# Cross attention by heads, the memory's projection inside the sampled softmax, and norms inside their projections

### Which function is being tuned?

```python
mem_h = rmsnorm(mem_prompt, mem_norm_g)
p_mem_k = (mem_h @ xk).reshape(B, n_mem, X_HEADS, X_HEAD_DIM)
p_mem_v = (mem_h @ xv).reshape(B, n_mem, X_HEADS, X_HEAD_DIM)
...
def hybrid_layer(x, mem_k, mem_v, rw_prev, wkv0, kc_past, vc_past, ks_past, vs_past, kw_past, vw_past, pos0, p):
    h = rmsnorm(x, p['norm_mix_g'])
    u = h @ p['w_in']
    o_rw, shift_new, wkv_new = rwkv7_mix(u[..., :RW_COLS], ...)
    ...
    o_nsa = nsa_attend(...)
    o_nsa = rmsnorm(o_nsa, p['nsa_norm_g'])
    x = x + jnp.concatenate([o_rw, o_nsa.astype(o_rw.dtype)], axis=-1) @ p['w_out']
    hx = rmsnorm(x, p['norm_x_g'])
    qx = (hx @ p['xq']).reshape(B, S, X_HEADS, X_HEAD_DIM) * (X_HEAD_DIM ** -0.5)
    pa = jax.nn.softmax(jnp.einsum('bshd,bmhd->bhsm', qx, mem_k).astype(jnp.float32), axis=-1)
    ox = jnp.einsum('bhsm,bmhd->bshd', pa.astype(mem_v.dtype), mem_v).reshape(B, S, X_WIDTH)
    x = x + ox @ p['xo']
    x = x + peer_ffn(rmsnorm(x, p['norm_ffn_g']), p['peer_wq'], p['peer_sub_keys'], p['peer_u'], p['peer_v'])
    return (x, ...)
```

### What was edited?

Three norms and the memory's norm are no longer stages: the projection runs on values that are scaled by the gain alone, the sums of squares run beside it, and each output is multiplied by the reciprocal root when it leaves PSUM. The norm of the sampled attention's output keeps its place, but the first eight chunks of the output projection, which do not need it, run meanwhile. The input projection's first four weight tiles run on the unnormed input; for the later ones the input is normed in place. The memory's key and value projections move into the softmax and value blocks of `nsa_sample`, in pieces between that block's own products, with their weights in slices of 1 MB. In cross attention softmax and products go by heads, and the sampled tokens' products use four column groups of TensorE at once. Weights of following stages are fetched earlier. The part of the experts' table that belongs to the last 136 tokens lies in two pieces of 28 and 100 columns, and each of its picks is two matmuls.

```diff
+AT_UT = KC * T
+HEAD = AT_UT + NCH * T
+TAIL = 16128
+MEMK, MEMV, RING_A = AT_UT, AT_UT + 1024, AT_UT + 2048
+CV, WO = RING_A, (RING_A + 4 * D, 0, D, 10240)
+CK, XG, RT, QX, OX = 0, 8192, 12944, 13472, 14528
...
-                        loads([(con[:, :], d["consts"]), (vec[:, :], d["vecs"]), (hT[:, :, :], d["x"]),
-                               (ptab[:, :], d["page_table"])])
-                        rms(hT, hT, "mix", KC, T, ahead=lambda sp: prime(sp, d["w_in"], ring))
-                        s_state = mix_in(g, hT, ring, uT, cat, rw)
...
-            rms(cat[:, 8:16, :], cat[:, 8:16, :], "nsa", 8, T, ahead=early)
-            project(d["w_out"], cat, xT, KC, ring, residual=True,
-                    ahead=lambda sp: sp.wait_ge(s_mem, 48))
-            memory(g, memk, memv, mT, wk, wv)
-        cross(g, memk, memv, xT, ring)
-        mem_st.close()
-        peer(g, xT, ring)
...
+                    s_state = mix_in(g, hT, ring, uT, cat, rw, ptab)
...
+        tail = sb(top, "tail", [P, TAIL])
+        zone = (head, tail)
+        xT = top.enter_context(nc.sbuf_tensor("xT", [P, KC, T], F32, side="right"))
+        ring = top.enter_context(nc.sbuf_tensor("ring", [P, RING, D], F32, side="right"))
+        out_project(g, zone, xT, ring)
+        q, keys, s_keys = cross(g, zone, xT, ring)
+        experts(g, xT, zone, q, keys, s_keys, ring)
...
-        g.rms(mT, mT, "mem", KC, TP)
...
+                sp.dma_start(g.vec[:, :], d["vecs"]).then_inc(s_vx, 16)
+                sp.dma_start(hT[:, :, :], d["x"]).then_inc(s_vx, 16)
+                sp.dma_start(ring[:, 0, :], d["w_in"][0]).then_inc(landed[0], 16)
+                sp.dma_start(g.con[:, :], d["consts"]).then_inc(s_con, 16)
+                sp.dma_start(ptab[:, :], d["page_table"]).then_inc(s_con, 16)
+                for n in range(1, RING):
+                    sp.dma_start(ring[:, n, :], d["w_in"][n]).then_inc(landed[n], 16)
...
+                for tile in range(2 * RING):
+                    i, n = tile // RING, tile % RING
+                    pe.wait_ge(landed[n], (i + r0) * 16)
+                    pe.wait_ge(drained[n], i + r0)
+                    for c in range(KC):
+                        if tile == 0:
+                            pe.wait_ge(s_xg, c + 1)
+                        if tile == RING:
+                            pe.wait_ge(s_hn, c + 1)
+                        mm = pe.matmul(ps[:, n, 0:T], ring[:, n, c * P:(c + 1) * P], hT[:, c, :],
+                                       start=(c == 0), stop=(c == KC - 1))
+                        if tile == RING - 1 and c < KC - 1:
+                            mm.then_inc(s_free, 1)
+                    mm.then_inc(used[n], 1)
+                    if tile == 0:
+                        pe.wait_ge(s_con, 32)
+                        for c in range(KC):
+                            pe.wait_ge(s_nsq, c + 1)
+                            mm = pe.matmul(ps[:, 7, 0:T], g.ones, squared[c], start=(c == 0), stop=(c == KC - 1))
+                        mm.then_inc(s_nsum, KC)
+
+                with pe.Fori(2, FIRST) as i:
...
+                act.wait_ge(s_vx, 32)
+                for c in range(KC):
+                    act.activation(squared[c], hT[:, c, :], ACT.Square).then_inc(s_nsq, 1)
+                act.wait_ge(s_nsum, KC)
+                act.activation(nrt, ps[:, 7, 0:T], ACT.Sqrt, bias=cst("eps")[:, 0:1], scale=1.0 / D).then_inc(s_nrt, 1)
...
+                dve.wait_ge(s_vx, 32)
+                for c in range(KC):
+                    dve.wait_ge(s_nsq, c + 1)
+                    dve.tensor_scalar(hT[:, c, :], hT[:, c, :], vcol("mix", c), None, ALU.mult).then_inc(s_xg, 1)
+                dve.wait_ge(s_nrt, 1)
+                link(dve, dve.reciprocal(nrr, nrt))
+
+                def first_copy(n):
+                    dve.wait_ge(used[n], r0 + 1)
+                    dve.tensor_tensor(uT[:, n, :], ps[:, n, 0:T], nrr, ALU.mult).then_inc(drained[n], 1)
+
+                for n in range(RING - 1):
+                    first_copy(n)
+                for c in range(KC):
+                    if c < KC - 1:
+                        dve.wait_ge(s_free, c + 1)
+                    else:
+                        dve.wait_ge(used[RING - 1], r0 + 1)
+                    dve.tensor_tensor(hT[:, c, :], hT[:, c, :], nrr, ALU.mult).then_inc(s_hn, 1)
+                first_copy(RING - 1)
...
+    def mem_weights(eng, i):
+        src = d["xk"] if i < 4 else d["xv"]
+        eng.dma_start(slots[i % 2], src[:, :, (i % 4) * P:(i % 4 + 1) * P]).then_inc(s_tile[i % 2], 16)
...
+                    sp.dma_start(mT, d["mem"]).then_inc(s_mem, 16)
...
+                    mem_weights(sp, 0)
+                    sp.dma_start(wk[:, :, :, :], d["win_k"]).then_inc(s_in, 16)
+                    mem_weights(sp, 1)
+                    for m in range(4):
+                        value_pages(sp, 0, m)
+                        value_pages(sp, 2, m)
...
+                @block.gpsimd
+                def _(pool):
+                    for m in range(4):
+                        value_pages(pool, 1, m, landed=s_vq[m])
+                        value_pages(pool, 3, m, landed=s_vq[m])
...
+                    per_sequence(6, 1, lambda b, p: uT[:, C_KS + p, TP + b:TP + b + 1])
+                    pe.wait_ge(s_v, 1)
+                    squares(0, 4)
+                    pe.wait_ge(s_v, 2)
+                    pe.matmul(ps[0:32, 7, 0:NCS], cst("gsum"), W[:, A_C:A_N], start=True, stop=True).then_inc(s_p, 1)
+                    squares(4, KC)
+                    pe.wait_ge(s_tile[0], 16)
+                    pe.wait_ge(s_xg, 8)
+                    mem_key_half(pe, 0, 0)
+                    pe.wait_ge(s_v, 3)
+                    pe.matmul(ps[:, 7, P:P + NBLK], cst("gexp", 32), wk2[:, :], start=True, stop=True).then_inc(s_p, 1)
+                    pe.wait_ge(s_xg, 16)
+                    mem_key_half(pe, 0, 1)
+                    pe.wait_ge(s_new, 1)
+                    per_sequence(5, 512, lambda b, p: wk[:, b, p, :])
+                    pe.wait_ge(s_tile[1], 16)
+                    pe.wait_ge(s_rt, n0 + 1)
+                    mem_key_half(pe, 1, 0)
+                    mem_key_half(pe, 1, 1)
+                    pe.wait_ge(s_tile[0], 32)
+                    pe.wait_ge(s_out, 1)
+                    mem_key_half(pe, 2, 0)
+                    mem_key_half(pe, 2, 1)
...
+                    for k in range(RING):
+                        sp.wait_ge(s_mm, 7 if k == 0 else 8)
+                        sp.dma_start(ring_a[:, k, :], d["w_out"][k]).then_inc(g.landed[k], 16)
+                    sp.wait_ge(s_out, 8)
+                    g.send(sp, [(d["o_memk"], memk), (d["o_memv"], memv)])
...
+                    for i in range(5, 8):
+                        act.wait_ge(s_mm, i - 1)
+                        mem_weights(act, i)
...
-                                if n % 4 == 0:
-                                    if half == 1 and bb == 2:
-                                        pe.wait_ge(s_vq[n // 4], 64)
-                                    else:
-                                        pe.wait_ge(s_vp[bb][n // 4], 64 * (half + 1))
+                                if n % 4 == 0 and bb == 0:
+                                    pe.wait_ge(s_vp[n // 4], 128 + 192 * half)
+                                    pe.wait_ge(s_vq[n // 4], 128 + 64 * half)
...
+                        if half == 0:
+                            pe.wait_ge(s_tile[1], 32)
+                            for c in range(KC):
+                                km = pe.matmul(ps[:, 2, 0:TP], slots[1][:, c, :], mT[:, c, :], start=(c == 0),
+                                               stop=(c == KC - 1))
+                            km.then_inc(s_mm, 1)
+                            pe.wait_ge(s_cp, 8)
+                            pe.matmul(ps[:, 4, 0:1], rrm[0:1, 0:P], ones[0:1, 0:1], start=True, stop=True)
+                            pe.matmul(ps[:, 4, 1:2], rrm[0:1, P:TP], ones[0:1, 0:1], start=True, stop=True
+                                      ).then_inc(s_xg, 1)
+                            for i in range(4, 8):
+                                pe.wait_ge(s_tile[i % 2], 16 * (i // 2 + 1))
+                                if i >= 5:
+                                    pe.wait_ge(s_out, i - 1)
+                                for m in range(2):
+                                    for c in range(KC):
+                                        km = pe.matmul(ps[:, 2 + (i + 1) % 2, m * P:(m + 1) * P],
+                                                       mT[:, c, m * P:(m + 1) * P], slots[i % 2][:, c, :],
+                                                       start=(c == 0), stop=(c == KC - 1))
+                                km.then_inc(s_mm, 1)
...
+def out_project(g, zone, xT, ring):
...
+            for c in range(8):
+                pe.wait_ge(s_sq, c0 + c + 1)
```

(187 more changed lines are left out.)

593 lines of the change are left out of this document (304 added, 289 removed).

### What did one profiled run look like?

One profiled execution on the slowest core, in us unless ns is written; L12 is line 12 of the kernel. 1 busy time (PEld: TensorE's weight loads), 2 busy tenths in 40 slices (PEclk: granted clock), 3 DMA queues, 4 the chain that ended last, 5 costly groups with the idle time before them and its releaser, 6 DMA issues. The chain is left out here.

```text
span 3315.9 us, 48589 instructions
## 1 busy us (share of the span) xinstructions
PE 2931.0 (88%) x19586; PEld 2261.4 (68%) x19586; DVE 833.1 (25%) x2609; ACT 322.4 (10%) x842; POOL 506.4 (15%) x558
## 2 busy tenths in 40 slices
PE   7999988789999737988799999999999999976676
PEld 5886877677544315756689999998888888732223
DVE  1114665456100021012106246001111111122122
ACT  1012000025200000000101211110000000000000
POOL 0000000000000010000000000103333333366664
PEclk9999998758799868998799999999999999987777
DMA  4443320114166457213246787889999999999998
GB/s 171 151 142 124 129 122 1 56 47 133 40 189 192 148 176 284 89 75 141 91 150 229 277 292 276 329 296 374 414 415 414 414 415 410 402 332 365 359 347 285
DMA packets 171037, 770.57 MB, mean 232 GB/s; under 512 B 20577, under 2 KB 39650, under 8 KB 124802
## 3 DMA queue, kind: packets, MB, share of 16 engines
q1 hardware_dynamic: 85874, 479.97, 39.1%
q0 software_dynamic: 76944, 281.05, 22.2%
q10 hardware_dynamic: 8064, 7.34, 0.7%
HBM read 758.81 MB, written 17.85 MB: 234 GB/s over the span
## 5 line engine op out<-in xcount | busy, mean ns | idle before, releaser
L1885 POOL DMA_INDIRECT zone<-in_peer_v,rows x528 | 496.5, 940 | 1555.6 <-DVE rows L2142 883.8
L1925 PEld LDWEIGHTS ps<-xT,ring 128*128 128x128 f32 x4096 | 483.3, 190 | 54.0 <-issue 54.0
L1925 PE MATMUL ps<-xT,ring 128*128 128x136 f32 x4096 | 504.1, 281 | 0.2 <-issue 0.2
L1898 PE MATMUL ps<-xT,ring 128*128 128x128 f32 x4096 | 462.8, 276 | 6.2 <-issue 5.2
L1898 PEld LDWEIGHTS ps<-xT,ring 128*128 128x128 f32 x4096 | 461.4, 193 | 7.4 <-issue 6.3
L1965 PE MATMUL ps<-zone,W 128*32 128x512 f32 x2112 | 311.9, 722 | 64.1 <-DMA zone<-in_peer_v,rows 56.0
L1319 PE MATMUL ps<-pages,uT 128*128 128x512 f32 x512 | 227.4, 600 | 0.8 <-PEq L1125 0.8
L1965 PEld LDWEIGHTS ps<-zone,W 128*32 128x32 f32 x2112 | 63.5, 124 | 230.6 <-issue 137.8
L473 PE MATMUL ps<-hT,ring_in 128*128 128x264 f32 x896 | 202.0, 389 | 10.1 <-PEq L196 10.1
L473 PEld LDWEIGHTS ps<-hT,ring_in 128*128 128x128 f32 x896 | 171.8, 192 | 40.3 <-issue 10.5
L2168 DVE TENSOR_SCALAR hot<-ps,con 128x512 f32<-128x512 f32 x66 | 49.5, 750 | 589.9 <-remote 289.5
(11 more groups left out here) (453 smaller groups left out, 2678.7 us busy)
## 6 DMA issues: line engine op xcount, KB each, us to landing
ring<-in_peer_u SPq DMA_DIRECT2D x256, 1024.0 KB
ring_in<-in_w_in SPq DMA_DIRECT2D x48, 1024.0 KB
pages<-in_k_pages SPq DMA_DIRECT2D x128, 384.0 KB, 3.7
ring<-in_w_out SPq DMA_DIRECT2D x16, 1024.0 KB
ring<-in_peer_wq SPq DMA_DIRECT2D x16, 1024.0 KB
zone<-in_peer_v,rows POOLq DMA_INDIRECT x528
o_win<-in_win SPq DMA_DIRECT2D x2, 4088.0 KB
vpages<-in_slc_v ACTq DMA_DIRECT2D x56, 128.0 KB, 3.3
```

What stands on the lines that cost most here:

```text
L1885: pool.indirect_dma_start(out=bufs[u % BUFS][:, c, :], out_offset=None, in_=table, in_offset=bass.IndirectOffsetOnAxis(ap=rows[:, t:t + 1] ...
L1898: mm = pe.matmul(ps[:, k, 0:P], ring[:, k, c * P:(c + 1) * P], hf[:, c, 0:P], start=(c == 0), stop=(c == KC - 1))
L1925: mm = pe.matmul(ps[:, j % 2, 0:TB], ring[:, k, c * P:(c + 1) * P], hf[:, c, P:T], start=(c == 0), stop=(c == KC - 1))
```

### What were the times without the change?

| what | value |
|---|---|
| time, median of 3 runs | 3315.36 us (3311.45 to 3315.43) |
| the profiled execution, its own time | 3317.54 us |
| its span | 3315.9 us |
| mean granted clock of TensorE | 0.906 of full speed |
| TensorE, matmuls | 2931.0 us busy, 88% |
| VectorE | 833.1 us, 25% |
| ScalarE | 322.4 us, 10% |
| GpSimd | 506.4 us, 15% |
| read from HBM, written | 758.81 MB, 17.85 MB |

### What did the forecast say?

Ahead of the experts TensorE was taken to set the pace, standing behind norms and barriers between projections. Terms 16 + 70 + 15 + 22 + 13 + 25 + 5 - 8 = 158 us saved, less a little for new waits, gave 3165 us, range 3125 to 3205.

### Did it help?

The kernel now needs 4.3% less time.

The changed kernel takes 3172.71 us (median of 8 runs, 3161.92 to 3180.46) against 3311.93 us for the kernel before (median of 8, 3306.93 to 3324.44). The ratio is 0.9574, with a 95% interval of 0.9554 to 0.9595: 139.2 us less.

What follows compares the result with a forecast made beforehand.

Steps and rivals of the forecast that it cites:

- That TensorE sets the pace inside the projections, with no gaps: Ahead of the experts: TensorE has no gaps inside projections and stands behind norms and barriers between them; no size given.
- An earlier first projection, 16 us: Input projection: begins near 13 instead of 36.0 us, but has about 7 us of squares inside; 16 us saved.
- The memory's products hidden in sampled attention, 70 us: Memory's 78 us norm and projection move into sampled attention; half the products vanish in the window block; 70 us saved.
- The charge of 8 us: Sampled attention: value tiles, whose weights queue behind the pages, lengthen it; 8 us net taken off the memory's saving.
- Norms ahead of the query and experts' projections, 15 and 22 us: Norm stages of 22.6 and 29.2 us ahead of these projections shrink to 7 us each; 15 and 22 us saved.
- The norm of sampled attention's output, 13 us: Norm after sampled attention, partly covered: 13 us saved, estimated from the two norms ahead of the query and expert projections.
- Cross attention from 55 to 30 us by column groups and pipelined heads: Cross attention, 55 us with 22.8 in one-column products, falls to 30 with four column groups and pipelined heads; 25 saved.
- The experts, 5 us gained and 8 us charged: Experts: an earlier first tile gives about 5 us; last-stretch picks, now two matmuls each, cost only 8 us.
- The strongest way to a slower kernel: Split picks delay freeing gather buffers, memory weights and pages block each other: 170 us more, 3330 us; slower given 0.02.
- an allowance for new waits for weights: Whole kernel: new waits for weights probably eat a little of the 158 us sum, which gives 3165 us.

### Why was the prediction right in size, and which of its steps missed?

**The main cause.** The kernel takes 139.2 us less (3172.71 for 3311.93 us) because TensorE no longer stands behind norms, barriers and the memory's stage between its projections. By one trace of each kernel, four norms moved into projections or partly covered by one, the first of them with the earlier start of the input projection, give 75 us (16.2 + 12.8 + 20.1 + 26.2), the memory's stage 46 us (78.2 us removed, 32.3 us added inside sampled attention), cross attention 23.5 us, and the experts' stretch is 2.7 us longer. Three runs bear on it directly. With one of the norms put back as a stage the kernel took 3190.09 us, 17.4 us more. With most of the memory's products and six of its eight weight loads left out it took 3139.26 us, 33.4 us less, where the whole of that work took 78 us as a stage. With the one-column products put back in cross attention it took 3180.94 us, 8.2 us more. The gains at the input projection, the sampled attention's output and the query projection are read from the traces alone; no run put those norms back.

**That TensorE sets the pace inside the projections, with no gaps: right.** After the change the stretch from the output projection to cross attention is 150.8 us long, with TensorE busy for 150.0 us at full granted clock. In sampled attention it was different, before and after: there the issuing of pages holds TensorE back.

**An earlier first projection, 16 us: right.** The first matmul starts at 12.25 us instead of 36.0 us and the squares' 7.1 us are inside; at the projection's end 16.2 us are left.

**The memory's products hidden in sampled attention, 70 us: this term was mis-sized, 46 us came.** The forecast let half of the products vanish in the block of the window scores, and charged 8 us for the other half beside the value pages. The first part held: from the end of the page scores to the first product of the value part it is 69.1 us before and after, though three key products were added, and with these left out it is 67.8 us. The charge of 8 us is what failed: the value block grew by 32 us, from 48.1 to 80.1 us. The kernel before had there (window, length, busy us of TensorE, its weight loads, VectorE, ScalarE and GpSimd, granted clock, DMA share, GB/s):

```profile
1210.36:1258.43 48.07, 32.59 (x337) 14.33 (x337) 0.69 (x1) 0.00 (x0) 8.65 (x16) 0.70 0.58 175
```

TensorE stood still for only 15.5 of these 48.1 us, and one key product and all value products, 39 us of matmuls in the changed kernel's trace, were put there. The larger part of the miss is a wait of 19.7 us for a slice of weights that ScalarE could start only behind 24 pages. Without that wait the block would be about 60 us, an estimate from the two numbers. With the slices started between the pages TensorE's waits for them fell to 6.7 us, the block took 66.7 us and the kernel 3157.53 us, 15 us less, with the same bytes moved. The forecast had named weights that queue behind pages, but sized them too low.

**A gain in the same place that no term of the forecast counted.** The window scores and the softmax are one block now and could have ended sooner, but SyncE's 32 pages took 63.5 us to issue instead of 47.4 us, because its queue stood for 16 us behind two slices of memory weights. With those slices started by ScalarE the pages took 46.6 us, the block 57.8 us instead of 69.1 us, sampled attention as a whole was 9.4 us shorter, and the kernel took 3162.31 us, 10 us less. The stall itself went along: ScalarE was now held up for 15 us. This order and the one with slices between pages were not run together.

**Norms ahead of the query and experts' projections, 15 and 22 us: right in kind, low in size, 20.1 and 26.2 us came.** The sum took only the norm stage less its squares. With the experts' norm put back the stretch grew by 17.6 of its 26.2 us. Most of the rest is the restart: the old stage let the projection wait 10.1 us behind its last square, with a barrier and all 16 scalings in between, the rebuilt one 3.5 us. Output and query projection also took 3 us less for the same products (115.9 + 28.8 us busy for 117.2 + 30.2 us); in their stretch the granted clock is 1.00, where it was 0.97 and 0.95 in the separate ones that began after a pause.

**The norm of sampled attention's output, 13 us: right,** 12.8 us, by the traces alone.

**Cross attention from 55 to 30 us by column groups and pipelined heads: right in size, 31.8 us, but not for the reason that was put first.** The prediction named the 22.8 us of one-column products. With these put back, cross attention took 36.5 us, only 4.7 us more; the other 18.8 of the 23.5 us come with the rest of the stage's change. The largest piece of that which the traces show is the sampled tokens' scores, which also went to four column groups. TensorE before, then after:

```profile
1533.29 14.00 PE L1673 MATMUL ps<-ck,Q 128*32 128x256 f32 x64
```

```profile
1425.62 3.66 PE L1832 MATMUL ps<-tail,ring 128*32 128x256 f32 x64
```

The same 64 instructions took 3.7 us instead of 14.0 us, both at a granted clock of 1.00. The Trainium skill, "TensorEngine Tiling (Array Packing)", section "Overview", states up to 4 times the speed where one dimension is at most 32; this trace agrees, with 3.8 times. What the pipelined heads alone give, no run shows. What now ends the stage is its loads: TensorE waits 9.6 us for the last one, so the pieces need not add up to the whole.

**The experts, 5 us gained and 8 us charged: the stretch came out 2.7 us longer, but that is within its spread.** The wait for the first expert tile and the key scores ahead of it fell only from 4.8 to 3.7 us, so the 5 us did not come. The picks, split in two, keep TensorE busy for 96.7 us instead of 72.7 us in the last stretch, where the row transfers are busy for 0.94 of the time, and that stretch is about 5 us longer. But from the experts' first product to the end of the span it is 1552.0 us in the kernel before, and 1554.7, 1556.0, 1548.7, 1547.7, 1552.4 and 1551.2 us in the changed kernel and the five kernels made from it, whose experts are all the same. So no cost of the split picks is shown, and no run put the single pick back. The strongest way to a slower kernel, 5 us more for each of 34 groups, did not come.

**Why the total was close in spite of the miss.** The terms summed to 158 us and 139 came. The memory's term was 24 us short, the two norms gave 9 us more than was forecast, and the 3165 us itself lay 8 us above the bare sum, as an allowance for new waits for weights. Such a wait came, at more than twice the allowance (19.7 us); that the norms made up for part of it was luck.

### What carries over to other kernels?

Work moved into another stage's idle time brings its loads along, and these join queues that may be what made the time idle: ask which queue issues them, behind what, and how long each issuing takes, before the bytes are counted. Start such loads between the parts of the long series instead of behind it, and do not put two transfers in many small pieces, one after the other, into a queue that has a series to issue next. When a slow form is replaced by a fast one, look for the load that lands next; here 22.7 us of one-column products became 8.4 us, and the stage gained 4.7 us.

### What did the runs show of the hardware?

**Issuing is work, and it can stall.** A page of 128 KB, its address read from a table, took 1.4 to 1.5 us to issue on SyncE and ScalarE (24 in 34.5 and 33.5 us in the value block) and 1.5 us on GpSimd. With two slices of 1 MB in pieces of 512 bytes started one soon after the other, the queue stood for 15 to 16 us: on SyncE the next page took 16.2 us to issue, on ScalarE the second slice itself 15.0 us:

```profile
1105.48 16.22 SPq L1300 DMA_DIRECT2D vpages<-in_slc_v  x1
```

```profile
1113.64 14.96 ACTq L1156 DMA_DIRECT2D head<-in_xk  x1
```

A slice started by itself took 0.55 to 0.7 us. Why the queue stands behind two of them is not shown. Before the change no such slices were in the queue, and the same 32 pages took 47.4 us.

**The same code took up to 23 us more or less.** From the fixed matmul near the input projection's end to the first page products nothing differs between the kernels, and yet this stretch was 520.4 us before, 509.6 us after, and 520.1, 525.6, 532.8, 522.3 and 526.9 us in the five experiments. The difference lies in the end of prompt attention: the windows below begin 410 us behind the fixed matmul in each kernel and end at the first page product. They are, in this order, before, after, and with the experts' norm put back as a stage (window, length, busy us of TensorE, its weight loads, VectorE, ScalarE and GpSimd, granted clock, DMA share, GB/s):

```profile
752.60:862.98 110.38, 103.88 (x514) 77.28 (x513) 67.22 (x217) 55.02 (x235) 0.00 (x0) 0.73 0.25 82
```

```profile
736.39:835.97 99.58, 92.07 (x500) 68.54 (x498) 66.17 (x212) 53.22 (x227) 0.00 (x0) 0.81 0.27 82
```

```profile
736.44:859.20 122.76, 118.27 (x515) 87.28 (x513) 67.61 (x218) 54.96 (x235) 0.00 (x0) 0.63 0.25 74
```

VectorE and ScalarE are busy for nearly the same time in all three, and TensorE for 92 to 118 us. Granted clocks of 0.73, 0.81 and 0.63 of full speed are mixtures of the two levels, 2.4 and 1.2 GHz, and the lower the clock, the longer the window. In the last 59.2 us of the third kernel's window the granted clock is 0.51, nearly all at 1.2 GHz, in a stretch of small products in which TensorE counts as busy for 57.7 us. Why the same products got one clock or the other is not shown. The profiled execution after was a lucky one: its stretch is the shortest of the seven, and its time, 3162.91 us, is 10 us below the median. A difference of profiles is therefore read stage by stage, and the unchanged stages are taken out first; the total of a single profile would have said 155 us where the medians say 139.
